# Both halves of a row gather ahead of the first of 32 expert passes, in a one-core hybrid decoder step

**Profile.** How to read it: one execution, slowest core, us unless ns; L and a number is a source line. 1 busy time by engine, 2 the same in 40 slices (tenths; PEclk the granted TensorE clock), 3 DMA queues, 4 the chain that set the end, 5 groups by cost and what they waited for, 6 DMA issues and landing times.

```text
span 1541.0 us, 18158 instructions
## 1 busy us (share of the span) xinstructions
PE 1421.5 (92%) x7527; PEld 811.6 (53%) x7527; DVE 634.6 (41%) x1233; ACT 238.7 (15%) x387; POOL 141.4 (9%) x128
## 2 busy tenths in 40 slices
PE   6999999999999999998999998999988899988996
PEld 4888887788864333333333333333333333335995
DVE  3698854644463223223223222322232232227565
ACT  4000055633300000000000000000000000005433
POOL 1000002223100000000000000000000000003232
PEclk9999999999999999999999999999999999999998
DMA  9935340244559999999999999999999999995551
GB/s 286 277 136 189 140 110 1 82 123 138 219 238 385 422 420 421 421 420 421 421 422 420 421 421 421 421 420 422 421 421 421 422 421 422 421 416 167 144 160 57
DMA packets 149854, 482.68 MB, mean 313 GB/s; under 512 B 8313, under 2 KB 90785, under 8 KB 99682
## 3 DMA queue, kind: packets, MB, share of 16 engines
q1 hardware_dynamic: 148426, 475.46, 79.0%
q0 software_dynamic: 912, 2.89, 0.7%
q10 hardware_dynamic: 432, 3.15, 0.5%
HBM read 479.06 MB, written 3.42 MB: 313 GB/s over the span
## 4 chain that ended last, share of the span: by engine, by line
DMA 45%; PE 42%; DVE 5%; ACT 5%; issue 1%; POOL 1%; DVEq 0%; SPq 0%; ACTq 0%; POOLq 0%
DMA ring<-in_w_up_dram 44%; PE ps L671 14%; PE ps L960 12%; PE ps L982 3%; PE ps L794 2%; PE ps L796 2%; PE ps L795 2%; ACT ring_r L1130 2%; DVE ring_r L1449 2%; PE ps L924 1%; POOL acc L571 1%; PE ps L647 1%; DVE zt L1743 1%; PE ps L685 1%; PE ps L815 1%
## 5 line engine op out<-in xcount | busy, mean ns | idle before, releaser
L960 PE MATMUL ps<-ring,xwin 128*64 128x512 f32 x1984 | 454.3, 598 | 64.3 <-DMA ring<-in_w_up_dram 64.3
L1677 DVE TENSOR_TENSOR hT<-hT,ps 128x528 f32<-128x528 f32 x256 | 171.6, 702 | 379.2 <-PE ps L924 377.9
L960 PEld LDWEIGHTS ps<-ring,xwin 128*64 128x64 f32 x1984 | 152.9, 137 | 320.2 <-issue 320.2
L671 PE MATMUL ps<-xT,ring 128*128 128x264 f32 x1024 | 234.1, 391 | 0.0
L982 PE MATMUL ps<-ring,hid 128*64 128x512 f32 x1024 | 228.5, 599 | 0.0
L671 PEld LDWEIGHTS ps<-xT,ring 128*128 128x128 f32 x1024 | 197.3, 193 | 34.5
L924 PE MATMUL ps<-sel,ysb 64*128 64x264 f32 x1024 | 162.7, 418 | 1.5 <-DVE ysb L1669 0.8
L924 PEld LDWEIGHTS ps<-sel,ysb 64*128 64x128 f32 x1024 | 87.2, 185 | 113.9 <-issue 100.6
L982 PEld LDWEIGHTS ps<-ring,hid 128*64 128x64 f32 x1024 | 71.1, 137 | 140.3 <-issue 129.6
L615 POOL COPY xwin<-xTs 128x1024 f32 x31 | 32.4, 1046 | 844.2 <-PE ps L960 824.4
L1225 ACT ACTIVATE sgl<-ps 64x512 f32<-64x512 f32 x32 | 18.8, 588 | 571.6 <-PE ps L960 571.6
(11 more groups left out here) (327 smaller groups left out, 1225.5 us busy)
## 6 DMA issues: line engine op xcount, KB each, us to landing
ring<-in_w_gate_dram SPq DMA_DIRECT2D x128, 1024.0 KB, 26.4
ring<-in_w_up_dram SPq DMA_DIRECT2D x128, 1024.0 KB, 26.0
ring<-in_w_down_dram SPq DMA_DIRECT2D x128, 1024.0 KB, 26.3
ring<-in_w_in_dram SPq DMA_DIRECT2D x32, 512.0 KB, 8.6
ring<-in_w_in_dram SPq DMA_DIRECT2D x16, 1024.0 KB, 8.4
ring<-in_w_out_dram SPq DMA_DIRECT2D x16, 1024.0 KB, 5.8
ring<-in_w_pg_dram SPq DMA_DIRECT2D x16, 1024.0 KB, 6.0
ring<-in_w_ple_dram SPq DMA_DIRECT2D x2, 1024.0 KB, 6.0
```

The costliest lines, as they stand in the source:

```text
L671: mm = pe.matmul(ps[:, n % 3, 0:TOK], w, rhs[:, k, :], start=(k == 0), stop=(k == kt - 1))
L960: mm = pe.matmul(ps[part * WIN:(part + 1) * WIN, 0, :], window(k), weights(2 * j + part)[:, kk * F:(kk + 1) * F], start=(k == 0), stop=(k ...
L1677: dve.tensor_tensor(pair, pair, ps[:, b:b + 2, 0:TOK], ALU.add).then_inc(sems["added"], 1)
```

**Starting point.**

- median of 3 runs: 1540.14 us (1537.93 to 1542.34)
- profiled execution, its own time: 1542.71 us
- its span, first to last instruction: 1541.0 us
- mean granted TensorE clock: 0.986
- busy in the span: PE 92%, DVE 41%, ACT 15%, POOL 9%
- HBM read: 479 MB, mean 313 GB/s over the span
- gather of the first half on PE: 427.5 to 440.3 us
- expert 0: 440.3 to 480.3 us
- down products of expert 31: 1388.9 to 1396.0 us

**Computes.**

```python
h = h + hier_moe(rmsnorm(h, norm2_g[l]), ...)

# hier_moe: each token picks one of 4 groups, then 2 of the 8 experts of that group
g_idx = jnp.argmax(g_logits, axis=-1)
top_v, top_i = lax.top_k(e_in, TOP_K)
expert_id = g_idx[:, None] * EXPERTS_PER_GROUP + top_i
...
hid = silu(einsum('nd,edf->nef', xt, w_gate[sl])) * einsum('nd,edf->nef', xt, w_up[sl])
out = out + einsum('nef,efd->nd', hid * combine[:, sl, None], w_down[sl])
```

**Change tried.** The call that makes the second half of the gather moves from the end of expert 0's gate and up steps to the place right behind the first half, ahead of expert 0. Nothing is added or removed.

```diff
@@ PE's program
         gather(0)
+        gather(1)
 
         def main_expert(e):
...
             def between(j):
                 if e and j < 3:
                     units(e - 1, (0, 2, 3)[j], (2, 1, 1)[j], main)
-                elif e == 0 and j == 3:
-                    gather(1)
```

**Estimate beforehand.** The prediction took a fixed-rate stream of expert chunk transfers (421 GB/s) as the bound. Block and new wait 17.7, less hole 3.5, plus clock 1.7, made +15.9 us on 1540.1: 1556.0 us, range 1550.5 to 1561.0.

**Outcome.** Run time went up by 1.0%.

| | before | changed |
|---|---|---|
| median, first comparison (4 runs each) | 1539.04 us | 1553.70 us (1553.00 to 1558.85) |
| median, second comparison (11 and 5 runs) | 1538.86 us | 1556.12 us (1554.30 to 1558.85) |
| profiled execution: own time, span | 1542.71, 1541.0 us | 1553.19, 1551.5 us |

The changed kernel is slower by 14.7 us, a ratio of 1.0101 (95% interval 1.0071 to 1.0130); the second comparison gives 17.3 us, 1.0113 (1.0096 to 1.0129). The forecast was 1556.0 us and +15.9, with a range of 1550.5 to 1561.0.

The account below looks back on a forecast made before the run.

Parts of the forecast that it names:

- The bound: Expert stage: a stream of expert chunk transfers at a fixed 421 GB/s sets the time, through its start and any stops.
- PE as the bound: Rival: PE sets the expert stage's time, so the delay is expert 1's 7.9 us, 1548 us; chance 0.06.
- a rate that makes up a delay: Rival: the transfers speed up from 421 to 428 GB/s and win back the delay, 1540 us; chance 0.04.
- The block: Second half's gather on PE, moved ahead of expert 0: delays the first release of a chunk buffer by 13.0 us.
- The new wait: PE stands still after four blocks of the second half until VectorE ends its table operations: 4.7 us.
- The clock: PE's granted clock falls after that standstill, slowing the 12 remaining blocks: 1.7 us, within 0 to 4.5.
- The hole: Gap in the transfers before chunks 16 to 20, which waited for the last gather block: closes, giving back 3.5 us.
- PE behind the change: Expert 1 begins 7.9 us later, covered by PE's slack; PE meets the stream near 555, up chunk waits 72 us.
- The sum: Whole kernel: 17.7 - 3.5 + 1.7 = +15.9 us, giving 1556.0 us.
- VectorE's second half is earlier: Rival: VectorE's second half needn't wait for the tables, so PE doesn't stand still: +9.5 us, 1550 us; chance 0.04.

Follow-up runs that it names:

- The two PE kernels: Kernel before, plus 36 unread float32 products on PE: ahead of expert 4 +1.1 us (1.0003), ahead of expert 0 +6.9 us (1.0043).
- the made hole: Changed kernel, with chunks 16 to 20 also waiting for expert 0's last down step: +23.2 us against the kernel before.
- the halves of 264: Kernel before, with gather halves of 264 columns instead of 296 and the 64 unused columns zeroed by GpSimd: -3.4 us, 0.9983.
- the kernel without the pause: Changed kernel, with VectorE taking the second half ahead of the table operations: +9.5 us against the kernel before, 1.0065.
- the filler: Changed kernel, with 28 unread products on PE between the second half's fourth and fifth blocks: +13.8 us against the kernel before, 1.0094.
- the repeat: The changed kernel run and profiled again, unedited: +17.3 us against the kernel before.
- the shorter second half: Kernel before, with the low-order parts of h left out of the gather's second half: -4.7 us, 0.9974.

**Why the prediction was right.**

- *The bound.* The stream has the same rate, 421 GB/s, in every kernel. 954.45 + (first use - 16.63) + (hole - 3.5) gives the measured stream of all nine other profiles to 0.4 us. The two PE kernels and the made hole rule out PE as the bound, and a rate that makes up a delay. ("Hole" is here what the stretches lose against 421 GB/s: nothing where chunk 16 follows right behind chunk 15 or 18.9 us behind chunk 8, 6.65 for the made hole, 2.2 for the halves of 264.)
- *The block*, forecast 13.0: 12.8, by the kernel without the pause.
- *The new wait*, forecast 4.7: PE's idle time is 4.34, and block 5 came 4.5 later than right behind block 4 (444.78 instead of 440.28). It began about a scaling after the table operations, as worked out; the first scaling came at the early one of the two ends given (0.50 us behind the copy).
- *The clock*, forecast 1.7 within 0 to 4.5: the 12 blocks took 454.69 - 444.78 = 9.9 us, 1.5 more than the 8.4 that they took behind the filler with the clock up; in the repeat 460.00 - 448.95 = 11.05, 2.6 more, and in the kernel with the made hole 11.0. The filler shows that the pause is the cause. The price is not one number but varies with the execution: that there would be a fall on the path was worked out, that its size lay so near 1.7 in the first profile was luck, as 1.7 was the price of another fall.
- *The hole*, forecast 3.5: 3.3 by the shorter second half, 3.3 by what the stream kept of the delay.
- *PE behind the change*: expert 1 came 61.8 us behind chunk 7 instead of 52.9, late by 9.0 and not 7.9, since the clock fell a second time, behind the 2.10 us in which L970 waited, and for longer than before (0.50 from 473 to 479, against the earlier trace rows). It was covered, as said. Where PE meets the stream was forecast too early: "near 555" is 128 us behind chunk 7, with waits of 72 us; PE met it 143.9 behind (566.72), and waited 68.4. With the two delays as measured (15.6 and 9.0, so 6.7 us less slack, 2.2 experts) the same working gives 141 us and 71.0. Most of the other 2.6 us of waits is work: in this profile the clock fell twice more behind that (0.90 and 0.93 over 680 to 700, 0.83 over 910 to 920), before only once (0.83 over 920 to 930), and the gate and up products took 456.2 us in all instead of 454.3. PE that works longer waits less, at no cost to the stream; the repeat, without such a fall, had 452.9 us of products and 71.3 of waits.
- *The sum*, forecast +15.9: by the terms as measured in the first profile 12.8 + 4.5 + 1.5 - 3.3 = 15.5; streams of +15.6 and +16.7, medians of +14.7 and +17.3. That the first median fell 2.3 us below the forecast is within the spread of the stages ahead.

The rival "VectorE's second half is earlier" was priced at +9.5; the kernel that makes it true gave +9.5, by another order on VectorE. It was not what the change did.

What stays open: why the fall of the clock took in 3.4 us of PE's work in one execution and 6 in two others (the repeat and the made hole) behind the same pause.

**What to carry to other kernels.**

Where a stage lives from a stream of transfers at a fixed rate, look for what releases its first transfer and for holes in the stretches; work on the path to the first release costs all of its length, and the same work later, where the engine has slack, costs nothing (8.2 us of it lengthened the stream by 7.8 us ahead of expert 0 and by 0.2 ahead of expert 4). Freeing buffers earlier is worth at most the hole that they cause (3.5 us here), and a free slot isn't used while the engine that issues stands at an earlier wait (in the changed kernel the last gather block was done by 454.7, and chunk 16 went out at 469.53, behind chunk 15). Before a block is moved, look at what its consumer does meanwhile: the tables on VectorE were hidden beside expert 0's products, and laid bare they cost 4.3 us and a slower clock behind them.

**What the runs showed of the hardware.**

- Products that nobody reads, laid into a pause of 4.3 us, shortened the path: they kept the clock at 1.00, where it fell to 0.50 behind the bare pause (446 to 449 in the first profile), and the 12 blocks after it took 8.4 us instead of 9.9 and 11.05.
- The clock can fall once the engine is at work again: in the first profile the pause ended at 444.78, and the stretch 445 to 450, in which PE was busy throughout, had 0.66. In the repeat it fell before the pause was over (0.54 from 448 to 449, PE back at 448.95).
- The same kernel's stages ahead differ by over 4 us between executions: chunk 7 went out between 422.8 and 427.4 us in the ten profiles. In the four where it was at 426.7 or later the mean granted clock from 200 to 300 us was 0.95, in the six others 0.97 or 0.98. Differences of 1 to 2 us between kernels were read from the intervals in one profile of each; the four times of the changed kernel alone spread over 5.9 us.
